# A two-layer hybrid backbone on eight cores: feed-forward seams reordered, first norms between slots, adaLN tiles one by one

### What does this kernel compute?

```python
def layer(x, cond, s0_h, s0_r, pos, p):
    mod = jax.nn.silu(cond.astype(jnp.float32)) @ p["ada_w"] + p["ada_b"]        # adaLN: 6 x 1024 columns
    mod = mod.reshape(cond.shape[:-1] + (6, D_MODEL))
    sh_m, sc_m, g_m, sh_f, sc_f, g_f = [mod[..., i, :][..., None, :] for i in range(6)]
    h = rmsnorm(x, p["norm_mix"]) * (1.0 + sc_m) + sh_m                          # "n1" in layer 0, "nn" after it
    y, S_a, S_b = token_mixers(h, p, s0_h, s0_r, pos)                            # HGRN2 + retention, both directions
    x = x + g_m * y
    h = rmsnorm(x, p["norm_ffn"]) * (1.0 + sc_f) + sh_f                          # "n2"
    gate, up = jnp.split(h @ p["w_up"], 2, axis=-1)
    x = x + g_f * ((jax.nn.silu(gate) * up) @ p["w_down"])
    return x, S_a, S_b
```

### Which lines change?

Five things are done together. (1) At the start SyncE loads the first 16 adaLN tiles in float32 in five parts, ScalarE and VectorE cast them, and only the first norm is made before the slots; norm i+1 is applied before slot i, half of its squares on VectorE. (2) The rest of the adaLN tiles are loaded singly, a slot ahead, 48 in layer 0 and 32 in slots 4 to 35 of layer 1. (3) norm n2 of block 0 stands before slot 45, the up projection is cut into pieces between slots 45, 46 and 47, and head norms of slots 45 and 46 move between pieces. (4) The order of SyncE's loads in the feed-forward changes: the second attention block at slot 45, ring loads further ahead, the third x block after ring loads. (5) Retention tables of layer 1 are made in layer 0's first down projection, the last norm of layer 0 is applied in two halves (slots 0 and 1), and the last block of the result is stored in two halves.

```diff
+ADA_TILES = (48, 32)
+
+ADA_PARTS = ((0, 4), (4, 8), (8, 10), (10, 12), (12, 16))
...
+        self.sum = self.out if t < 45 else None
...
+def ada_slot(n):
+
+
+    if n >= ADA_TILES[0]:
+        return 1, n - ADA_TILES[0] + 4
+    return 0, n if n < 1 else 1 + (n - 1) // 2 if n < 7 else n - 3
+
+
+def ada_load_slot(n):
+
+    l, t = ada_slot(n)
+    if l == 1:
+        return l, t - 1
+    return (0, 0) if n < 2 else (0, ada_slot(n - 2)[1] + 1)
+
+
 def ada_of(l, t):
 
-    if l != 0 or t >= 40:
-        return []
-    return [(0, 16 + i) if i < 32 else (1, i - 32) for i in (2 * t, 2 * t + 1)]
+    return [divmod(16 + n, 48) for n in range(sum(ADA_TILES)) if ada_slot(n) == (l, t)]
+
+
+def ada_number(la, ja):
+    return la * 48 + ja - 16
...
     for t in range(44):
+        if l == 0 and t == 0:
+            steps.append(("n1", 0))
+        if l == 0 and t < NBLK - 1:
+            steps.append(("n1", t + 1))
         steps.append(("slot", t))
-        if l == 1 and t == 0:
-            steps.append(("last_norm", 0))
-    steps += [("slot", 44), ("out", 0), ("slot", 45), ("norm2", 0), ("up", 0, 0, 11), ("slot", 46),
-              ("up", 0, 11, NFF), ("slot", 47)]
+        if l == 0 and t < NBLK - 2:
+            steps.append(("sq1", t + 2))
+        if l == 1 and t < 2:
+            steps.append(("last_norm", 0, 4 * t, 4 * t + 4))
+    steps += [("slot", 44), ("out", 0), ("norm2", 0), ("slot", 45), ("up", 0, 0, 2), ("sum", 45), ("up", 0, 2, 4),
+              ("slot", 46), ("up", 0, 4, 6), ("sum", 46), ("up", 0, 6, 8), ("slot", 47), ("up", 0, 8, NFF)]
     for i in range(NBLK):
...
+        adt = [hT[:, :, :].rearrange("p k t -> p (k t)").bitcast(F32).rearrange("p (j c) -> p j c", c=1024),
+               RH[:, 16384:28672].bitcast(F32).rearrange("p (j c) -> p j c", c=1024)]
+        adw = [adt[0][:, j, :] if j < 10 else adt[1][:, j - 10, :] for j in range(16)]
...
             pw.wait_ge(setup_dve, 11)
-            pw.wait_ge(ada_first, 16)
+            for kc in range(KC):
+                square_sum(("n1", 0, 0), kc)
             for j in range(16):
+                pw.wait_ge(ada_cast if j % 2 == 0 else ada_castd, j // 2 + 1)
                 ada(0, j, adf[:, j, :, :])
-            for i in range(NBLK):
-                for kc in range(KC):
-                    square_sum(("n1", 0, i), kc)
             for l in range(L):
                 for st in layer_steps(l):
                     if st[0] == "slot":
                         slot(l, st[1])
+                    elif st == ("n1", 0):
+                        for kc in range(KC):
+                            square_sum(("n1", 0, 1), kc)
+                    elif st[0] == "sq1":
+                        for kc in range(KC):
+                            square_sum(("n1", 0, st[1]), kc)
                     elif st[0] == "out":
...
+            for kc in range(1, KC, 2):
+                vector_squares(("n1", 0, 0), kc)
+            decay_masks(0, range(H))
+            for j in range(1, 16, 2):
+                vw.wait_ge(ada_first[ada_part(j)], 16)
+                ve.tensor_copy(out=adf[:, j, :, :].rearrange("p k c -> p (k c)"), in_=adw[j]).then_inc(ada_castd, 1)
+                if j >= 3:
+                    ada(0, j - 3)
+                    ada(0, j - 2)
+            ada(0, 14)
+            ada(0, 15)
...
+                            if i == 0 and l + 1 < L and f < H:
+                                decay_tables(l + 1, (f,))
...
             def load_ada(l, t):
-                tiles = ada_of(l, t)
-                if not tiles:
-                    return
-                if t > 0:
-                    gw_.wait_ge(s["pj_full"], C("pj_full", ("ada",) + ada_of(l, t - 1)[1]))
-                else:
-                    gw_.wait_ge(s["h"], C("h", (("n1", 0, NBLK - 1), KC - 1)))
-                la, j = tiles[0]
-                src = adaw_d[la, :, j:j + 2, :].rearrange("p t (k c) -> p t k c", c=128)
-                po.dma_start(out=adr, in_=src).then_inc(ada_in, 16)
+
+                for n in range(sum(ADA_TILES)):
+                    if ada_load_slot(n) != (l, t):
+                        continue
+                    if n >= 2:
+                        gw_.wait_ge(s["pj_full"], C("pj_full", ("ada",) + divmod(14 + n, 48)))
+                    if l == 1:
+                        gw_.wait_ge(s["h"], C("h", (("nn", 0, NBLK - 1), KC - 1)))
+                    la, ja = divmod(16 + n, 48)
+                    src = adaw_d[la, :, ja, :].rearrange("p (k c) -> p k c", c=128)
+                    po.dma_start(out=adr[:, n % 2, :, :], in_=src).then_inc(ada_in[n % 2], 16)
...
             def store_x(l, i):
                 n, b = x_buffer(l, i), ORDER2[l][i]
-                sw.wait_ge(s["nt"], C("nt", (("nn", l, i), KC - 1)))
                 dst = x_d if l + 1 < L else yT_d
-                sp.dma_start(out=dst[:, :, b * TB:(b + 1) * TB], in_=xbuf[n]).then_inc(s["x_out%d" % n], 16)
+                parts = 2 if l == L - 1 and i == NBLK - 1 else 1
+                for part in range(parts):
+                    k0, k1 = part * KC // parts, (part + 1) * KC // parts
+                    sw.wait_ge(s["nt"], C("nt", (("nn", l, i), k1 - 1)))
+                    sp.dma_start(out=dst[:, k0:k1, b * TB:(b + 1) * TB],
+                                 in_=xbuf[n][:, k0:k1, :]).then_inc(s["x_out%d" % n], 16)
...
+            load_x(-1, 0)
+            for i, (j0, j1) in enumerate(ADA_PARTS):
+                dst = adt[0][:, j0:j1, :] if j0 < 10 else adt[1][:, j0 - 10:j1 - 10, :]
+                sp.dma_start(out=dst, in_=adaw_d[0, :, j0:j1, :]).then_inc(ada_first[i], 16)
+            load_x(-1, 1)
             ahead = 0
             for l in range(L):
                 for st in layer_steps(l):
-                    if st[0] == "slot":
+                    if st[0] == "n1" and st[1] + 2 < NBLK:
+                        load_x(-1, st[1] + 2)
...
                         if t == 43:
                             load_oc(l, 0)
+                        if t == 45:
+                            load_oc(l, 1)
                         if t == 47:
                             load_x(l, 1)
-                            load_x(l, 2)
-                            load_oc(l, 1)
+                            if l + 1 < L:
+
+                                sw.wait_ge(s["R3"], C("R3", (l, NITEM - 1)))
+                                sw.wait_ge(s["so3"], C("so3", (l, NITEM - 5 + ORDER2[l].index(0))))
+                                sp.dma_start(out=tab, in_=tab_d).then_inc(tab_in, 16)
                     elif st[0] == "out":
                         ahead += 4
-                        loads_up_to(ahead)
+                        loads_up_to(ahead + 4 if st[1] == 0 else ahead)
                     elif st[0] == "up":
                         i, j0, j1 = st[1:]
                         if i > 0 and i + 1 < NBLK:
                             load_oc(l, i + 1)
                         ahead += j1 - j0
-                        loads_up_to(ahead - 8)
                         if i > 0:
+                            loads_up_to(ahead - 8)
                             store_x(l, i - 1)
+                            loads_up_to(ahead - 3)
                             if i + 2 < NBLK:
                                 load_x(l, i + 2)
-                        loads_up_to(ahead)
+                        elif j1 == NFF:
+                            loads_up_to(ahead - 6)
+                            load_x(l, 2)
+                        loads_up_to(ahead + 4 if i == 0 else ahead)
...
```

More of the change, by code:

```diff
@@ L42 @@
 C_HB = 392
-NCST = 520
+C_Q = 520
+NCST = 522
 A_DP = 0
@@ L49 @@
 A_TP1 = 512
-A_P = 640
-A_Q = 641
-NTAB = 642
+NTAB = 640
 O_SC = 0
@@ L176, in tensor_groups @@
     g += one("a", l, Slot(t).ret_second)
-    g += one("ss", l, Slot(t).out)
+    g += one("ss", l, Slot(t).sum)
     g += one("v0", l, Slot(t).value) + one("v1", l, Slot(t).value)
@@ L246, in ring_loads, with ada_part, vector_square @@
     return loads
+def ada_part(j):
+    return [j0 <= j < j1 for j0, j1 in ADA_PARTS].index(True)
+def vector_square(key, kc):
+    return key[0] == "n1" and kc % 2 == 1
 def x_buffer(l, i):
@@ L268, in norm, with apply @@
         for kc in range(KC):
-            C.add("nsq", (key, kc))
+            C.add("nsd" if vector_square(key, kc) else "nsq", (key, kc))
             C.add("nmm", (key, kc))
         C.add("nrs", key)
-    def apply(key):
-        for kc in range(KC):
+    def apply(key, first=0, last=KC):
+        for kc in range(first, last):
             C.add("nt", (key, kc))
@@ L280, in count_events @@
         group(("ada", 0, j), "D")
-    for i in range(NBLK):
-        norm(("n1", 0, i))
-        apply(("n1", 0, i))
-        C.add("x_in%d" % x_buffer(-1, i), ("n1", 0, i))
+    norm(("n1", 0, 0))
     for l in range(L):
@@ L342, in count_events @@
                 if w.out is not None:
-                    for s in ("o", "sqh", "rs", "w"):
+                    for s in ("o", "sqh"):
```

(137 more changed lines are left out.)

89 lines of the change are left out of this document (44 added, 45 removed).

### Where does the old version spend its time?

How to read it: one execution, slowest core, us unless ns; L and a number is a source line. 1 busy time by engine, 2 the same in 40 slices (tenths; PEclk the granted TensorE clock), 3 DMA queues, 4 the chain that set the end, 5 groups by cost and what they waited for, 6 DMA issues and landing times.

```text
span 3062.5 us, 45982 instructions; the slowest of 8 cores (3039.7 to 3062.5 us)
## 1 busy us (share of the span) xinstructions
PE 2427.3 (79%) x14452; PEld 1227.0 (40%) x14712; DVE 1365.7 (45%) x2614; ACT 1308.5 (43%) x2132; POOL 795.2 (26%) x885
## 2 busy tenths in 40 slices
PE   1378787776676989899995776877677698989997
PEld 0145344443332434344443433444343243434443
DVE  1366766777531223232216767576653122323222
ACT  4654757455441313132327465756653131313221
POOL 0154756556310000000004466555631000000000
PEclk9899879987788999999997988899778899999999
DMA  7474565654334555646533334244222555464653
GB/s 169 94 116 80 101 116 93 109 96 91 88 93 144 171 183 157 190 153 195 169 108 80 73 66 91 50 82 75 48 91 81 155 165 186 156 190 150 183 169 122
DMA packets 132283, 377.45 MB, mean 123 GB/s; under 512 B 11728, under 2 KB 34512, under 8 KB 130128
## 3 DMA queue, kind: packets, MB, share of 16 engines
q1 hardware_dynamic: 111168, 291.65, 31.4%
q0 software_dynamic: 20880, 82.85, 16.9%
HBM read 421.64 MB, written 74.45 MB: 162 GB/s over the span
## 4 chain that ended last, share of the span: by engine, by line
PE 63%; ACT 11%; DVE 8%; issue 7%; DMA 7%; POOL 1%; SPq 1%; DVEq 0%; another core or an unknown queue 0%; ACTq 0%; POOLq 0%
PE pj L680 52%; DVE u_s L1413 3%; PE pj L711 3%; DMA rh_s<-w_up_b 2%; PE pA L694 2%; DMA rr_s<-xT 2%; ACT L1186 1%; ACT rh_s L1186 1%; ACT hT_s L1026 1%; PE pA L790 1%; PE pA L784 1%; DVE tn_s L1365 1%; DMA rh_s<-w_out_b 1%; ACT L1206 1%; PE pO L825 1%
## 5 line engine op out<-in xcount | busy, mean ns | idle before, releaser
L680 PE MATMUL pj<-hT_s,rh_s 128*128 128x512 bf16 x3448 | 775.0, 384 | 73.2 <-DMA rh_s<-w_up_b 42.5
L680 PEld LDWEIGHTS pj<-hT_s,rh_s 128*128 128x128 bf16 x3520 | 347.4, 99 | 498.1 <-issue 95.0
L1661 DVE TENSOR_TENSOR rh_s<-pj,u_s 128x512 bf16<-128x512 f32 x220 | 152.1, 692 | 634.8 <-PE pj L680 540.3
L680 PE MATMUL pj<-rh_s 128*128 128x512 bf16 x1722 | 389.9, 379 | 3.7 <-DVE rh_s L1661 1.9
L1298 ACT ACTIVATE u_s<-pj 128x512 f32<-128x512 f32 x220 | 130.8, 594 | 510.6 <-PE pj L680 510.4
L1413 DVE SCALAR_TENSOR_TENSOR u_s<-u_s,g_s,pP 128x128 f32<-128x128 f32 x624 | 216.0, 346 | 92.0 <-PE pP L752 28.7
L680 PEld LDWEIGHTS pj<-rh_s 128*128 128x128 bf16 x1760 | 171.4, 98 | 209.4 <-issue 3.2
L680 PE MATMUL pj<-hT_s,gw_s 128*128 128x512 bf16 x598 | 209.4, 509 | 39.3 <-ACT rsh_s L1206 17.7
L680 PE MATMUL pj<-hT_s,hw_s 128*128 128x512 bf16 x930 | 229.3, 399 | 9.4 <-DVE sgg_s L1525 4.1
L680 PE MATMUL pj<-ro_s,rh_s 128*128 128x512 bf16 x626 | 152.5, 389 | 49.7 <-DMA rh_s<-w_out_b 49.0
L1585 DVE SCALAR_TENSOR_TENSOR rr_s<-pj,small_s,rr_s 128x512 f32<-128x512 f32 x96 | 72.0, 750 | 264.4 <-PE pj L680 256.0
(11 more groups left out here) (164 smaller groups left out, 3638.2 us busy)
## 6 DMA issues: line engine op xcount, KB each, us to landing
rh_s<-w_up_b SPq DMA_DIRECT2D x220, 512.0 KB, 4.0
rh_s<-w_down_b SPq DMA_DIRECT2D x80, 704.0 KB, 4.2
w_up_b<-w_up POOLq DMA_DIRECT2D x44, 512.0 KB, 7.3
tn_s<-ada_w POOLq DMA_DIRECT2D x40, 512.0 KB, 5.5
rh_s<-w_out_b SPq DMA_DIRECT2D x40, 512.0 KB, 5.1
rr_s<-xT SPq DMA_DIRECT2D x8, 2048.0 KB, 11.1
ro_s<-rope SPq DMA_DIRECT2D x32, 512.0 KB, 7.1
w_down_b<-w_down POOLq DMA_DIRECT2D x16, 704.0 KB, 8.8
```

Source lines behind the costliest of these rows:

```text
L680: i = pe.matmul(po[:, :], lhsT=w[:, kc, :], rhs=src[:, kc, :], start=(kc == 0), stop=(kc == nk - 1))
L1661: ve.tensor_tensor(out=act[:, j, :], in0=pu[:, :], in1=gate[j % 2], op=ALU.mult).then_inc(s["pj_dve"], 1)
```

### What were the times without the change?

| | |
|---|---|
| timed runs | 3070.45, 3209.64, 3349.23 us |
| profiled execution | 3063.58 us, span 3062.5 us |
| granted TensorE clock | 0.912 on the slowest core |
| PE / DVE / ACT / POOL busy | 2427.3 / 1365.7 / 1308.5 / 795.2 us |
| chain that ended last | PE 63%, ACT 11%, DVE 8%, issue 7%, DMA 7% |

### Faster or slower?

Change in run time: -5.2%.

The changed kernel takes 2906.41 us (median of 8 runs, 2899.57 to 2910.77); the kernel before, in runs beside it on the same chip, 3063 to 3070 us. The ratio is 0.9476 (95% interval 0.9462 to 0.949): faster by 5.2%, some 160 us. Executions stretched by a lower clock on one die or both are left out of all ranges and ratios.

What follows compares the result with a forecast made beforehand. The chain of waits was 63% TensorE, standing still at the start, feed-forward seams and layer seam. Gains summed to 155 us, less 20 us throttling, against 3070 us: 2935 us forecast, range 2880 to 2995.

Steps and rivals of the forecast that it cites:

- a deduction of 20 us for a cost that did not come: TensorE's granted clock, 0.99 in the feed-forward but 0.83 to 0.92 in the slots: 20 us of gain returns as throttling.
- The feed-forward term: Feed-forward seams: about 45 us from output weights, 28 from up weights, 8 from the norm before the first up projection.
- 45 of 49 us for output weights: Second output projection, waiting 24.3 and 24.7 us behind x and attention loads: ring loads ahead remove about 45 us.
- 28 of 42.5 for up weights: Up weights waiting behind a store and an x load, 42.5 us in all: 28 us taken as gain.
- 8 us for the wait of the first up projection on its norm: Norm before the first up projection, costing 13.4 us: 8 us taken as gain.
- The start: Before and in the first slots: slot 0 earlier, its adaLN wait gone, norms partly paid back; net gain 55 us.
- slot 0 was forecast 70 us earlier: Start: one norm of five ahead and adaLN tiles cast on ScalarE and VectorE bring slot 0 some 70 us earlier.
- 32 had been counted for norms inside them: Filling slots: the other four norms cost 8 us each of the 14.7 each took ahead, 32 us back.
- the layer seam: Between the layers, TensorE busy 6.0 of 25 us: norm and tables moved and halved give about 16 us.
- the last store: End of the kernel: the last store gives 3 us.
- the adaLN tiles, forecast as even: AdaLN tiles moved into layer two cost there what they free in the first: zero.
- The feared 4 us per slot for single tiles in layer 1: Second layer: single adaLN loads hold TensorE 4 us in each of 32 slots, about 3065 us; within 2%, chance 0.06.

### Why was the prediction right, and which terms were off?

The forecast was 2935 us, 2880 to 2995; measured 2906 us. Direction and range were right. The sum was near in part by luck: its two largest terms were off by 28 and 33 us in opposite directions, and what is left of the error is mostly a deduction of 20 us for a cost that did not come.

**The main cause: waits for weights behind other loads in SyncE's queue.** The feed-forward stretches, from the first output projection to the last down projection, shrank by 56.8 us in each layer, 113.6 of 158.8 us. With only the feed-forward part put into the kernel before, it ran in 0.96 (0.955 to 0.965) of its time, against 0.9476 for the whole change. With only the order of the loads changed the ratio was 0.9723, and with the old order put back under the new steps 0.9795. So the order of the queue is the larger half, 80 us alone, and the moved norm and cut up projection add some 36 us on top of it (15 us without it). The 80 and 36 are near figures, as the order tried alone also put one x load later than the change does.

**The feed-forward term was too small, 81 against 114 us.** The forecast took 45 of 49 us for output weights, 28 of 42.5 for up weights, and 8 us for the wait of the first up projection on its norm. Gone are 49 us, 33.1 us (42.5 to 9.4) and, in the two layers together, 15.3 us (26.7 to 11.4): the norm's wait had been counted in one layer only. These are 97.4 us on the slowest core. By the medians of the cores the waits fell by 94 us, and nearly all of the rest, 18 us, is busy time: the same matmuls took 1254 us where they had taken 1272, at a granted clock of 0.992 against 0.952. For this the forecast had no term.

**That faster code would give 20 us back as throttling was wrong in sign.** The forecast read 0.99 as the clock of the feed-forward, from a stretch with little waiting; over the whole feed-forward stretches it was 0.952 before. In the last 16.8 us of the wait at the second output projection the granted clock was 0.50, and in the next 7.5 us 0.71, so that 25 matmuls ran where 36 run in the changed kernel at 1.00. Over that seam the mean clock rose from 0.85 to 0.95. Removing a wait removed its slow restart too. In the slots the clock went from 0.88 to 0.87, so little was given back there.

**The start was put at 55 us and gave 27.4.** Two of its steps failed. First, slot 0 was forecast 70 us earlier and came 50.3 earlier (116.6 to 66.3). Its projections stand in TensorE's order behind the squares of the second norm, and TensorE stood 14.7 us for these, of which ScalarE waited 6.8 for the norm's x block to land. Second, the slots 0 to 4, without the adaLN wait of 18.6 us, went from 62.4 to 103.9 us, 41.5 us more where 32 had been counted for norms inside them. (50.3 + 18.6 - 41.5 is the 27.4.) The price of the norms themselves was about right: with adaLN tiles spread so that none came late, slots 0 to 4 took 99.7 us with the four norms between them and 66.2 us with all five norms ahead, so 33.5 us for four. The rest of the 41.5 is late tiles and what was not taken apart.

**Moving the norms earned nothing.** With tiles spread as above, the move brought slot 0 31.9 us earlier and cost those 33.5 us: slot 5 began at 164.2 us with all five norms ahead and at 165.8 us with them between the slots. The forecast had each norm ahead at 14.7 us, counted from a root to a sum of squares; from root to root it is 15.0 before, but in the changed form, with half of the squares on VectorE, a norm made ahead took 11.8 us. What gained at the start is the rest: with all norms ahead slot 0 already began 18.6 us earlier than before, by the new loads, the casts on ScalarE and VectorE and the shared squares, and slots 0 to 4 were 14.8 us shorter without the adaLN wait in slot 0. How the 18.6 us split among loads, casts and squares was not run.

**Near the forecast:** the layer seam, forecast 16 us and measured 14.1; the last store, 3 and 2.9; the adaLN tiles, forecast as even, 12.3 us less in the slots of layer 0 and 11.5 more in those of layer 1. None of these was tried alone, so that the tiles made the 12.3 and 11.5 us is read from the place of the change; with only the feed-forward part changed the slots kept their length within about 2 us. The feared 4 us per slot for single tiles in layer 1 was 0.4 (11.5 us over 32 tiles).

In sum: 28 us too much at the start, 33 too little in the feed-forward, and 20 us taken off for a cost that did not come.

### What carries over to other kernels?

A queue that fills a ring in program order must be read as a schedule: whatever stands ahead of the next weights, here 5 MB of x and attention blocks, delays them however early the compute steps come, and moving the steps only moves the wait (with the new steps under the old order, 24 us for output weights became 24.6 us for up weights). Read each repeated seam once per layer, and price a removed TensorE wait with its slow restart: here 18 us of matmul time came with 94 us of waits. Work moved from ahead of a pipeline into its filling slots may be no gain: ahead or between came out the same. That ScalarE was busy 77 of 104 us in those slots is the likely reason; it was not tested.

### What was not expected of the hardware?

Behind a wait of 24.3 us without a matmul the first 7.5 us ran 25 matmuls, at a granted clock of 0.71, and the following 7.7 us ran 37 at 1.00. The wait is not the whole of its price. In the last 16.8 us of the wait the DMA share was 0.99 at 313 GB/s: the four output-weight loads took 15.9 to 17.2 us each from issue to landing when they followed, in the same queue, two x blocks of 2 MB and 1 MB of attention, against a median of 4.2 us over the changed kernel. The Trainium skill says in DMA: Bandwidth & Descriptors, Queues, rings and completion order, that on each DMA engine descriptors are consumed in ring order; these landing times agree.
